# Masked level scores of the gated linear attention: a predicated copy into the score tile becomes a product with a mask and an add on GpSimd

**Profiler page.** How to read it: one execution, slowest core, us unless ns; L and a number is a source line. 1 busy time by engine, 2 the same in 40 slices (tenths; PEclk the granted TensorE clock), 3 DMA queues, 4 the chain that set the end, 5 groups by cost and what they waited for, 6 DMA issues and landing times.

```text
span 1019.3 us, 16389 instructions
## 1 busy us (share of the span) xinstructions
PE 987.2 (97%) x6658; PEld 903.9 (89%) x6658; DVE 691.2 (68%) x991; ACT 570.6 (56%) x800; POOL 119.9 (12%) x113
## 2 busy tenths in 40 slices
PE   6999999999999999899999999999999999999996
PEld 6998879999988887787999998888988899999985
DVE  5786677888864666857788886466555566854754
ACT  6736747566643576765756564356554556434342
POOL 4000302343310000000133331001000000000000
PEclk9999999999999999999999999999999999999998
DMA  9544257786556555316766655646735543656541
GB/s 318 192 165 138 70 136 191 198 244 194 180 193 206 169 168 200 106 61 185 197 167 192 179 182 191 206 131 199 238 131 166 165 129 121 203 170 189 184 145 42
DMA packets 165643, 174.38 MB, mean 171 GB/s; under 512 B 4094, under 2 KB 132592, under 8 KB 165568
## 3 DMA queue, kind: packets, MB, share of 16 engines
q1 hardware_dynamic: 163376, 167.92, 52.7%
q0 software_dynamic: 2160, 5.41, 1.7%
q10 hardware_dynamic: 32, 0.01, 0.0%
HBM read 172.25 MB, written 1.07 MB: 170 GB/s over the span
## 4 chain that ended last, share of the span: by engine, by line
PE 85%; ACT 7%; DVE 4%; issue 2%; DMA 1%; POOL 0%; SPq 0%; POOLq 0%; ACTq 0%; DVEq 0%
PE bank L821 42%; PE bank L802 21%; PE bank L840 13%; PE bank L856 4%; ACT w_hi L1156 2%; PE bank L885 1%; DVE w_lo L1459 1%; ACT le_s L1384 1%; ACT le L1255 1%; PE bank L945 1%; DMA h<-in_x 1%; ACT L1255 1%; ACT le_s L1392 0%; PE bank L991 0%; ACT x_hi L1305 0%
## 5 line engine op out<-in xcount | busy, mean ns | idle before, releaser
L1459 DVE TENSOR_TENSOR w_lo<-w_raw,w_hi 128x2048 fp32r<-128x2048 f32 x157 | 358.6, 2288 | 185.5 <-ACT w_hi L1156 185.5
L1156 ACT ACTIVATE w_hi<-w_raw 128x2048 fp32r<-128x2048 f32 x157 | 299.8, 1914 | 263.1 <-PE bank L821 145.9
L821 PE MATMUL bank<-x_hi,w_hi 128*128 128x256 f32 x912 | 260.4, 286 | 2.7 <-issue 2.6
L821 PE MATMUL bank<-x_lo,w_hi 128*128 128x256 f32 x912 | 258.3, 283 | 0.0
L821 PE MATMUL bank<-x_hi,w_lo 128*128 128x256 f32 x912 | 258.2, 283 | 0.0
L821 PEld LDWEIGHTS bank<-x_hi,w_hi 128*128 128x128 f32 x912 | 175.3, 192 | 3.8 <-issue 3.3
L821 PEld LDWEIGHTS bank<-x_lo,w_hi 128*128 128x128 f32 x912 | 175.3, 192 | 0.2
L821 PEld LDWEIGHTS bank<-x_hi,w_lo 128*128 128x128 f32 x912 | 175.2, 192 | 0.0
L802 PE MATMUL bank<-w_hi,x_hi 128*128 128x512 f32 x256 | 102.2, 399 | 3.7 <-DVE w_lo L1459 1.8
L682 POOL TENSOR_TENSOR gf<-sgate,cc 128x256 f32<-128x256 f32 x44 | 82.0, 1864 | 161.7 <-ACT sgate L1177 161.7
L802 PE MATMUL bank<-w_hi,x_lo 128*128 128x512 f32 x256 | 99.9, 390 | 0.0
(11 more groups left out here) (338 smaller groups left out, 1549.1 us busy)
## 6 DMA issues: line engine op xcount, KB each, us to landing
w_raw<-in_ffn_up SPq DMA_DIRECT2D x88, 512.0 KB, 5.2
w_raw<-in_w_in SPq DMA_DIRECT2D x35, 1024.0 KB, 5.4
w_raw<-in_ffn_down SPq DMA_DIRECT2D x22, 1024.0 KB, 5.0
w_raw<-in_ab_w_in SPq DMA_DIRECT2D x14, 1024.0 KB, 5.3
w_raw<-in_ple_gate SPq DMA_DIRECT2D x8, 1024.0 KB, 5.1
w_raw<-in_c_w_in SPq DMA_DIRECT2D x6, 1024.0 KB, 5.2
w_raw<-in_ab_w_out SPq DMA_DIRECT2D x4, 1024.0 KB, 5.1
w_raw<-in_w_mem_kv SPq DMA_DIRECT2D x4, 1024.0 KB, 5.3
```

The source lines that it names most:

```text
L821: mm = pe.matmul(bank[b][:, c * 256:c * 256 + 256], wv[w][:, k, c * P:(c + 1) * P], x[:, k, :], start=(k == 0 and m == 0 and not (first an ...
L1156: act.activation(whi[n % RING][:, :], raw[n % RAW][:, :], ACT.Copy).then_inc(*mark("weights_hi", ("hi", n)))
L1459: dve.tensor_tensor(wlo[n % RING][:, :], raw[n % RAW][:, :], plain(whi[n % RING][:, :]), ALU.subtract).then_inc(*mark("weights_lo", ("lo", ...
```

**Timings so far.**

- median of 3 runs: 1022.68 us (1021.0 to 1022.86)
- profiled execution: time, span: 1021.0 us, 1019.3 us
- PE busy: 987.2 us, 97%
- DVE busy: 691.2 us, 68%
- ACT busy: 570.6 us, 56%
- POOL busy: 119.9 us, 12%
- granted TensorE clock, share of full speed: 0.997
- chain that ended last: PE 85%, ACT 7%, DVE 4%, POOL 0%

**Computes.**

```python
b = jnp.cumsum(lfc, axis=2)
rel = jnp.where(causal[:, :, None], b[:, :, :, None, :] - b[:, :, None, :, :], -jnp.inf)
scores = jnp.einsum('bhtk,bhsk,bhtsk->bhts', qc, kc, jnp.exp(rel))
o = o_inter + jnp.einsum('bhts,bhsv->bhtv', scores, ic)
```

**Patch.** VectorE no longer copies a level's scores under a predicate. It multiplies the bank by the level's mask into `prod`, a tile with two halves that the levels use in turn, and the bank is free from then on (`claim(b, ("prod", li))`). GpSimd adds `prod` to `sc_in` for levels 0 to 5; the last level's add is done by VectorE behind its own multiply. `level_prod` is there before the change as well, unused.

```diff
@@ GpSimd @@
+                elif kind == "hg_mask":
+                    li = args[0]
+                    if 0 <= li < DIAGONAL - 1:
+                        pool.wait_ge(*at(("sc", li - 1) if li else ("diagonal", 1)))
+                        pool.wait_ge(*at(("prod", li)))
+                        a = later(sc_in[:, :, :], LEVELS[li])
+                        pool.tensor_tensor(a, a, level_prod(li), ALU.add).then_inc(*mark("scores_summed", ("sc", li)))
@@ TensorE @@
-                        claim(b, ("sc", li))
+                        claim(b, ("prod", li))
@@ VectorE, hg_mask @@
-                dve.wait_ge(*at(("sc", li - 1) if li else ("diagonal", 1)))
+                if li >= 2:
+                    dve.wait_ge(*at(("sc", li - 2)))
                 half = LEVELS[li]
-                mask = later(masks[:, li:li + 1, :], half).bitcast(I32).to_broadcast([P, HG_HEADS * TT, 64 // half, half])
-                dve.copy_predicated(later(sc_in[:, :, :], half), mask, bank[level_bank(li)][:, :].rearrange("p (b n c) -> p b n c", b=HG_HEADS * TT, c=half)).then_inc(*mark("level_scores", ("sc", li)))
+                mask = later(masks[:, li:li + 1, :], half).to_broadcast([P, HG_HEADS * TT, 64 // half, half])
+                dve.tensor_tensor(level_prod(li), bank[level_bank(li)][:, :].rearrange("p (b n c) -> p b n c", b=HG_HEADS * TT, c=half), mask, ALU.mult).then_inc(*mark("masked_scores", ("prod", li)))
+                if li == DIAGONAL - 1:
+                    a = later(sc_in[:, :, :], half)
+                    dve.wait_ge(*at(("prod", li)))
+                    dve.wait_ge(*at(("sc", li - 1)))
+                    dve.tensor_tensor(a, a, level_prod(li), ALU.add).then_inc(*mark("scores_summed_v", ("sc", li)))
```

**Predicted.** The prediction took TensorE's panel chain to bound the kernel until 103 us, then the ScalarE, VectorE and GpSimd work releasing TensorE at 113; terms on the path summed to 0 to +0.2 us, giving 1022.6 us, range 1021.0 to 1024.3.

**Outcome.** The edit cost 0.67% of the run time.

| | before | after |
|---|---|---|
| median | 1022.77 us (4 runs, 1021.0 to 1022.93) | 1028.86 us (4 runs, 1027.34 to 1029.16) |
| ratio of after to before | | 1.0067, 95% interval 1.0054 to 1.0080 |
| span of the profiled execution | 1019.3 us | 1028.0 us |
| granted TensorE clock, share of full speed | 0.997 | 0.993 |

The account below looks back on a forecast made before the run.

Parts of the forecast that it names:

- A different VectorE beat in that stretch can only use slack: Between 56 and 103 us, where TensorE runs from panel to panel without waiting: VectorE changes there cost nothing.
- GpSimd's adds: Six 128x512 adds, levels 0 to 5, 1.5 to 4.1 us each; at 1.5 us level 5 ends at 109.1, costing nothing.
- each multiply: Seven VectorE multiplies replacing predicated copies, 0.69 us each, from a two-source instruction on equally fine slices at 99.77.
- The multiply and add of level 6: On VectorE in sequence at 113.71: about 1.4 to 1.5 us where the copy took 1.31; TensorE does not wait.
- The delay of that instruction: VectorE's first subtraction from zs, after level 6 at 113.71: 0.1 to 0.3 us later, with TensorE not waiting for it.
- The faster mask of level 5: VectorE saves about 0.6 us at level 5, but idles until ScalarE's first logarithm at 109.80, so no gain.
- The rival of the forecast: Level-5 add takes 4.1 us or stalls behind softplus sums, GpSimd masks late: TensorE waits 1 to 3 us; slower 0.12.
- the five adds thought harmless: GpSimd's adds of levels 0 to 4: each has seven us for an estimated 1.5 to 4.1 us.
- The chance of 0.12 for slower: Whole kernel: slower 0.12, within 0.2% 0.82, faster by over 0.2% 0.06.

Follow-up runs that it names:

- the six kernels: Before 1022.77, after 1028.86; changed kernel with five adds later 1023.02, zero writes for adds 1023.4, 14 filler matmuls 1027.47, all adds on VectorE 1027.58 us.

**Why the prediction was wrong.**

The forecast was no change, 1022.6 us in a range of 1021.0 to 1024.3; the kernel took 1028.86, 0.67% slower. The main cause is a collision of two engines: GpSimd's add starts while VectorE runs a pair of two-source subtractions, and the second takes 1.76 instead of 0.69 us, in each of five levels. With every instruction kept, and only the start of five adds put off by 1.2 us until the subtractions were done, the kernel took 1023.02 us, the time of the kernel before (1023.04 us on the same chip).

**"A different VectorE beat in that stretch can only use slack": this step failed.** The chain of waits ran on TensorE from panel to panel up to 103 us, and I took it for a wide margin beside it. It said who was last, not by how much. Beside it ran a round trip, once for each of the levels (halves of 64, 32 and so on): VectorE's exponents (the pair of subtractions), ScalarE's exponential and its split of the weights, VectorE's split, the mask, the next exponents. VectorE's idle time in it (1.12 us for each exponential) was part of the trip. The nearness could be read in the profile before, on ScalarE's timeline: ahead of the softplus that sets TensorE's next release ScalarE waited for TensorE only 0.61 us, and once 0.19 us at 88.76.

```profile
102.76 1.91 ACT L1156 ACTIVATE w_hi<-w_raw 128x2048 fp32r<-128x2048 f32 x1 [0.61 <-PE bank L802]
104.58 3.03 ACT L1329 ACTIVATE sp__80<-sp__80 128x768 f32<-128x768 f32 x4
```

Five subtractions 1.07 us longer are 5.35 us. TensorE's release by GpSimd's first triangular masks came 4.46 us later, measured from VectorE's mask of level 0 (48.93 us against 44.47): the slack was about 0.9 us in all. With all adds on VectorE, 0.7 us more per level, no subtraction was stretched, the release still came 2.72 us later and the kernel took 1027.58 us. So any time added to the trip beyond the slack counts, and not only what GpSimd adds.

**The prediction priced GpSimd's adds, but not what they do to VectorE: a term of the sum was missing.** I had estimated the add at 1.5 to 4.1 us by doubling a 128x256 product of 0.73 us at best and 2.05 us usually. It took 1.29 us with VectorE idle, and 1.57 to 1.59 us beside the subtractions. The 2.05 us were no length of its own: in the trace before, such a product lay beside VectorE's two-source split and ended 0.61 us behind it (180.75 to 181.36), VectorE first and then GpSimd:

```profile
178.47 2.28 DVE L1459 TENSOR_TENSOR w_lo<-w_raw,w_hi 128x2048 fp32r<-128x2048 f32 x1
```

```profile
179.31 2.05 POOL L682 TENSOR_TENSOR gf<-sgate,cc 128x256 f32<-128x256 f32 x1 [4.04 <-ACT sgate L1177]
```

The product of 0.73 us, at 169.22, lay where VectorE stood idle. A spread of 0.73 to 2.05 us for one shape was thus the sign that one of these two instructions waits for the other. There GpSimd was the one to wait. After the change the order turned: the add, started at 78.06 in the first subtraction, ended at 79.63, and the second subtraction ended at 80.18, 0.55 us later, so most of its 0.69 us still lay ahead of it. With the adds started later it was the same with VectorE's next multiply: the add ended at 79.54, the multiply at 80.09. The Trainium skill, page "SBUF — State Buffer", section "Who interferes with whom", says that a VectorE instruction with two SBUF inputs contends with a GpSimd instruction that reads SBUF, that the pair of ports is locked for a whole instruction, and that the order of issue decides who waits. The trace agrees for the add: it came ahead of the second subtraction and lost 0.3 us behind the first (1.58 against 1.29), and VectorE lost 1.07 us.

**Not foreseen: the clock.** TensorE's wait at the end of the levels grew from 1.36 to 3.44 us, and the granted clock was 0.75 and 0.83 of full speed from 112 to 120 and from 120 to 128 us, around this wait and behind it, so part of the work there ran at 1.2 instead of 2.4 GHz: a pair of matmuls of 128x128 took 0.43 us up to 121.84 and 0.22 us from 123.01 on. With 14 matmuls in the wait whose result nobody uses, which left the release as late as before, the clock stayed at 1.00, the stretch up to the next panel took 13.21 us instead of 15.48, and the kernel 1027.47 us instead of 1028.86. So of the 6.1 us about 4.5 are TensorE's longer waits and 1.4 the clock. In the two profiled executions, 8.7 us apart, it is 4.5 and 2.3 us. Of the rest 0.6 us lie ahead of the mask of level 0 (69.13 against 68.56), whose start differs by up to 0.9 us between the six kernels, and 1.4 us behind the start of the next panel (133.54); their cause stays open.

**Right, but for one small term:** each multiply took 0.68 us where 0.69 was forecast. The multiply and add of level 6 took 1.52 us to the next instruction (forecast 1.4 to 1.5) and TensorE did not wait for them. The delay of that instruction, VectorE's first subtraction from zs, was forecast as 0.1 to 0.3 us and was 0.41: the copy before took 1.31 us, but the next instruction had started 1.11 us behind it. The faster mask of level 5 gave nothing, as VectorE then waited 2.20 us for the logarithm, where it had waited 1.58.

**The rival of the forecast named the wrong add.** It gave a late add of level 5 the price of 1 to 3 us, for 1023.7 to 1025.7 us in all. That add was done at 114.07, 1.8 us before GpSimd's first mask; the harm was done by the five adds thought harmless. The chance of 0.12 for slower was too low for a change that gives a second engine work beside two-source instructions of VectorE.

That GpSimd reads is what matters, as far as the runs show it. With writes of zeros in place of the six adds, whose scores were thus missing, the kernel took 1023.4 us. A write overlapped the first subtraction by 0.48 us and the second by 0.12 us, both subtractions took 0.68 us, and the write took 0.52 us where it takes 0.53 with VectorE idle. The same section of the Trainium skill, page "SBUF — State Buffer", says that a GpSimd instruction that only writes does not contend with such a VectorE instruction, and the trace agrees.

What is not shown: why the clock falls after the short wait of 1.36 us in some executions and not in others, and why GpSimd's triangular masks, unlike its add, cost VectorE's softplus sums nothing.

**What to carry to other kernels.**

Before work goes to an idle GpSimd, look at what VectorE runs at the moment it would start, not at GpSimd's share: a two-source VectorE instruction and a GpSimd add held each other up here (1.76 us for 0.69 and 1.58 for 1.29), and one more wait that moves the add into VectorE's own wait (here for ScalarE's exponential) can take the whole cost away. A chain that runs on TensorE says nothing of how far behind the next chain is; follow the round trip of the other engines and take its slack from the waits that those engines have for TensorE (0.61 us here), not from their idle time. Where one shape of instruction shows two durations, find out why before one of them is used as its price.

**What was unexpected of the hardware.**

- An add and a subtraction that overlapped for a part of their time cost 1.07 us on VectorE and 0.3 us on GpSimd: the subtraction did not run on slowly beside the add, it ended 0.55 us behind it.
- The same engines side by side need not cost VectorE anything: beside GpSimd's triangular masks, which read one tile, VectorE's four softplus sums, with two sources each, took 3.98 us: 0.97 for the first, ahead of the masks, and 3.0 for the other three. GpSimd alone paid there: a mask took up to 1.12 us, and 0.41 behind the sums. Beside the later of these masks VectorE's multiply of a PSUM bank with a mask took its usual 0.68 us, while the add of two tiles in SBUF took 0.89 us where it takes 0.69 alone.
- The granted clock after a TensorE wait of 1.36 or 1.37 us at the same place fell in one profiled execution and not in two others; after 3.44 and 3.11 us it fell in both. It cost 1.7 to 2.8 us each time.
